# Projection loads of a fused attention and FFN block in one queue, with a quarter of two rotary tables loaded and spread on chip

### Which function is being tuned?

```python
z = x @ w_in[l]                                  # q, k, v | pool | gates
q = apply_rope(heads(z[..., :o0]), cos, sin)     # 8 heads of 64
k = apply_rope(heads(z[..., o0:o1]), cos, sin)
v = heads(z[..., o1:o2])
...
# apply_rope: t1, t2 are the halves of a head, cos and sin have 32 columns
concatenate([t1 * cos - t2 * sin, t2 * cos + t1 * sin], axis=-1)
...
y_attn = moba_attention(q, k, v) @ w_branch_attn   # own block and top 3 past blocks of 256 keys
y_pool = multiscale_pool(u_pool, ...) @ w_branch_pool
x = layer_norm(ALPHA * x + (g_attn * y_attn + g_pool * y_pool) @ w_out)
x = layer_norm(ALPHA * x + conv_ffn(x))            # gated MLP with a causal convolution
```

### Which lines change?

All loads of the projections go through GpSimd's queue, in the order in which they are used. For chunks 0 and 1 only rows 0 to 31 of each rotary table are loaded, and ScalarE (cosine) and VectorE (sine) copy them to the other three groups of 32 rows. The tile of x for chunk 1 is loaded as two halves without waiting for the first half of chunk 0; the pairs of chunks 0 and 1 run their matmuls over the first half of the contraction and then over the second, and for the first four heads the key and query pairs of chunk 1 run together, both over the first half and then both over the second (4 banks). The two scratch sets for the products now alternate from pair to pair. The load of AM waits for the second weight tile. One copy of a single column on ScalarE is added at the start.

```diff
@@ -488,17 +488,28 @@
         ld(ropeS[i][:], ropeS_d[:, c * 512:(c + 1) * 512], after)
 
 
+    def rope_first(c):
+        for t_, d_ in ((ropeC, ropeC_d), (ropeS, ropeS_d)):
+            ld_cast(t_[c][0:32, :], d_[0:32, c * 512:(c + 1) * 512])
+
+    def rope_spread(c):
+        for k in range(1, 4):
+            act(ropeC[c][32 * k:32 * k + 32, :], ropeC[c][0:32, :], AF.Copy)
+            cp("dve", ropeS[c][32 * k:32 * k + 32, :], ropeS[c][0:32, :])
+
     ld_cast(wqk[0][:], wqk_d[0])
     for i in range(2):
         ld_cast(xc[0][:, 4 * i:4 * i + 4, :], xT_d[0][:, 4 * i:4 * i + 4, :])
-    rope_load(0, [wqk[0][:]])
-    ld(small[:], small_d)
+        if i == 0:
+            rope_first(0)
+    ld_cast(small[:], small_d)
     ld_cast(wqk[1][:], wqk_d[1])
-    ld_cast(xc[1][:], xT_d[1], [xc[0][:, 0:4, :]])
+    rope_first(1)
+    for i in range(2):
+        ld_cast(xc[1][:, 4 * i:4 * i + 4, :], xT_d[1][:, 4 * i:4 * i + 4, :])
     ld_cast(wqk[2][:], wqk_d[2])
     ld_cast(wqk[3][:], wqk_d[3])
-    rope_load(1, [xc[0][:, 4:8, :]])
-    ld(AM[:], am_d)
+    ld(AM[:], am_d, [wqk[1][:]])
     ld_cast(wv[:], wv_d)
     ld_cast(wu[:], wu_d)
     ld_cast(wpool[:], wpool_d)
@@ -508,10 +519,12 @@
     ld_cast(identb[:], ident_d)
     memset("dve", uh[:], 0.0)
     memset("pool", mhalf[:], -0.5)
+    act(rs[:, 0:1], uh[:, 0, 0:1], AF.Copy)
     for i in range(2):
         memset("dve", qc[i][64:72, :, :], 0.0)
         memset("dve", kmbd[i][:], 0.0)
     memset("dve", Vp[:].rearrange("p t r c -> p (t r) c")[:, :, 64:128], 1.0)
+    rope_spread(0)
 
 
     def late_loads():
@@ -532,56 +545,77 @@
         for e in due:
             e[1]()
 
-    def rope_pair(c, w, st, tq):
+    def rope_pairs(c, pairs):
         rC, rS = ropeC[1 if c == 1 else 0], ropeS[1 if c == 1 else 0]
-        for hf in range(2):
-            b = nbank()
-            for dt in range(8):
-                mm(b[:, :], wqk[w // 2][:, hf, dt, :], xc[c][:, dt, :], dt == 0, dt == 7)
-                if dt % 4 == 3:
-                    yield 4
-            if hf == 0:
-                tt("dve", tq[0][:], b[:, :], rC[:], ALU.mult)
-                tt("dve", tq[1][:], b[:, :], rS[:], ALU.mult)
-            else:
-                tt("dve", tq[2][:], b[:, :], rS[:], ALU.mult)
-                tt("pool", st[:, 0, :], tq[0][:], tq[2][:], ALU.subtract)
-                tt("dve", tq[3][:], b[:, :], rC[:], ALU.mult)
-                tt("pool", st[:, 1, :], tq[1][:], tq[3][:], ALU.add)
-            tile_end()
-
-    def kq_early(c, g, kind):
+        bk = {}
+        for d0, d1 in (((0, 4), (4, 8)) if c < 2 else ((0, 8),)):
+            for p, (w, st, tq, fin) in enumerate(pairs):
+                for hf in range(2):
+                    if d0 == 0:
+                        bk[p, hf] = nbank()
+                    b = bk[p, hf]
+                    for dt in range(d0, d1):
+                        mm(b[:, :], wqk[w // 2][:, hf, dt, :], xc[c][:, dt, :], dt == 0, dt == 7)
+                        if dt % 4 == 3:
+                            yield 4
+                    if d1 < 8:
+                        continue
+                    if hf == 0:
+                        tt("dve", tq[0][:], b[:, :], rC[:], ALU.mult)
+                        tt("dve", tq[1][:], b[:, :], rS[:], ALU.mult)
+                    else:
+                        tt("dve", tq[2][:], b[:, :], rS[:], ALU.mult)
+                        tt("pool", st[:, 0, :], tq[0][:], tq[2][:], ALU.subtract)
+                        tt("dve", tq[3][:], b[:, :], rC[:], ALU.mult)
+                        tt("pool", st[:, 1, :], tq[1][:], tq[3][:], ALU.add)
+                    tile_end()
+                if d1 == 8:
+                    fin()
+
+    hs_n = [0]
+
+    def kq_early(c, *gks):
         cs = slice(c * 512, (c + 1) * 512)
-        yield from rope_pair(c, 4 * g + 2 * kind, hst[g][kind][:, :, cs], tqs[c])
-        if kind == 0:
-            defer(3, lambda: kmeans(c, g, hst[g][0][:, :, cs]))
-            defer(5, lambda: kmeans_bd(c, g))
-        if c == 0:
-            return
-        for hf in range(2):
-            for hh in range(4):
-                h = 4 * g + hh
-                src = hst[g][kind][hh * 32:(hh + 1) * 32, hf, :]
-                ps_ = slice(hf * 32, (hf + 1) * 32)
-                if kind == 0:
-                    mv_sb(kh[ps_, h, 0:1024], src)
-                else:
-                    mv_sb(qall[ps_, :, h, :], src.rearrange("p (c n) -> p c n", c=2))
+
+        def fin(g, kind):
+            if kind == 0:
+                defer(3, lambda: kmeans(c, g, hst[g][0][:, :, cs]))
+                defer(5, lambda: kmeans_bd(c, g))
+            if c == 0:
+                return
+            for hf in range(2):
+                for hh in range(4):
+                    h = 4 * g + hh
+                    src = hst[g][kind][hh * 32:(hh + 1) * 32, hf, :]
+                    ps_ = slice(hf * 32, (hf + 1) * 32)
+                    if kind == 0:
+                        mv_sb(kh[ps_, h, 0:1024], src)
+                    else:
+                        mv_sb(qall[ps_, :, h, :], src.rearrange("p (c n) -> p c n", c=2))
+
+        pairs = []
+        for g, kind in gks:
+            pairs.append((4 * g + 2 * kind, hst[g][kind][:, :, cs], tqs[hs_n[0] % 2], (lambda g, kind: lambda: fin(g, kind))(g, kind)))
+            hs_n[0] += 1
+        yield from rope_pairs(c, pairs)
 
...
@@ -705,12 +739,15 @@
             done.add(("R", c))
 
 
-        for i, (c, g, kind) in enumerate(((0, 0, 0), (0, 0, 1), (1, 0, 0), (1, 0, 1),
-                                          (0, 1, 0), (1, 1, 0), (0, 1, 1), (1, 1, 1))):
-            yield from kq_early(c, g, kind)
-            if i == 0:
-                ts("dve", hb[:], bgate, 0.5, None, ALU.mult)
-                ts("dve", ps0[:], pscale[:, 0:1], 0.5, None, ALU.mult)
+        yield from kq_early(0, (0, 0))
+        ts("dve", hb[:], bgate, 0.5, None, ALU.mult)
+        ts("dve", ps0[:], pscale[:, 0:1], 0.5, None, ALU.mult)
+        yield from kq_early(0, (0, 1))
+        rope_spread(1)
+        yield from kq_early(1, (0, 0), (0, 1))
+        for g, kind in ((1, 0), (1, 1)):
+            yield from kq_early(0, (g, kind))
+            yield from kq_early(1, (g, kind))
         rope_load(2)
         for r in range(4):
             yield from v_tile(0, r)
```

More of the change, by code:

```diff
@@ L571, in kq_pair @@
     def kq_pair(c, g, kind):
         st = kst if kind == 0 else qst[g]
[L573 to L581, removed]
@@ L582, in kq_pair, with fin @@
-        if kind == 0:
-            defer(3, lambda: kmeans(c, g, st))
-            defer(5, lambda: kmeans_bd(c, g))
+        def fin():
+            for hf in range(2):
+                for hh in range(4):
+                    h = 4 * g + hh
+                    src = st[hh * 32:(hh + 1) * 32, hf, :]
+                    if kind == 0:
+                        mv_sb(kh[hf * 32:(hf + 1) * 32, h, c * 512:(c + 1) * 512], src)
+                    else:
+                        mv_sb(qc[c % 2][hf * 32:(hf + 1) * 32, h, :], src)
+            if kind == 0:
+                defer(3, lambda: kmeans(c, g, st))
+                defer(5, lambda: kmeans_bd(c, g))
@@ L586, in kmeans @@
+        yield from rope_pairs(c, [(4 * g + 2 * kind, st, tqs[1 if c == 3 and kind == 1 else 0], fin)])
     def kmeans(c, g, st):
```

### Where does the old version spend its time?

One profiled execution on the slowest core, in us unless ns is written; L12 is line 12 of the kernel. 1 busy time (PEld: TensorE's weight loads), 2 busy tenths in 40 slices (PEclk: granted clock), 3 DMA queues, 4 the chain that ended last, 5 costly groups with the idle time before them and its releaser, 6 DMA issues.

```text
span 984.3 us, 16898 instructions; the slowest of 8 cores (974.1 to 984.3 us)
## 1 busy us (share of the span) xinstructions
PE 934.5 (95%) x4992; PEld 473.7 (48%) x4992; DVE 581.6 (59%) x1066; ACT 454.6 (46%) x832; POOL 224.2 (23%) x227
## 2 busy tenths in 40 slices
PE   3878998999999999899999999999999999999996
PEld 1334555566666664344444444444444444444442
DVE  4368956464433332465468778762777666664756
ACT  0146676667777762145545465652003555554000
POOL 3354555421111122244412323220000000000000
PEclk9989999999999999999999999999999999999999
DMA  8963110323212149853367573599233544440221
GB/s 135 174 138 73 34 34 12 78 55 64 60 34 55 34 102 162 154 160 97 108 117 156 135 140 81 95 223 171 105 111 109 122 71 84 70 84 0 97 97 65
DMA packets 31386, 95.73 MB, mean 97 GB/s; under 512 B 4864, under 2 KB 8448, under 8 KB 30528
## 3 DMA queue, kind: packets, MB, share of 16 engines
q0 software_dynamic: 12384, 52.37, 31.8%
q1 hardware_dynamic: 18912, 42.28, 13.4%
HBM read 125.89 MB, written 16.78 MB: 145 GB/s over the span
## 4 chain that ended last, share of the span: by engine, by line
PE 81%; DMA 7%; DVE 5%; issue 4%; ACT 1%; POOL 1%; DVEq 0%; SPq 0%; ACTq 0%; POOLq 0%
PE ps L416 81%; DMA wm<-wm 3%; DMA ropeS<-ropeS 3%; DMA xT<-xT 1%; DVE t L436 1%; DVE cbuf L449 1%; DVE hT L436 1%; POOL P L436 1%; DVE row L449 1%; PE ps L420 1%; ACT cbuf L433 1%; ACT abuf L433 0%; DVE PT L818 0%; DVE kmbd L599 0%; DVE row L436 0%
## 5 line engine op out<-in xcount | busy, mean ns | idle before, releaser
L416 PE MATMUL ps<-x1T,wgu 128*128 128x512 bf16 x1408 | 310.9, 379 | 4.3 <-DVE hT L436 2.2
L416 PEld LDWEIGHTS ps<-x1T,wgu 128*128 128x128 bf16 x1408 | 137.2, 98 | 171.3 <-issue 8.3
L449 DVE SCALAR_TENSOR_TENSOR cbuf<-abuf,small,cbuf 128x512 f32<-128x512 f32 x176 | 145.1, 825 | 100.3 <-ACT cbuf L433 89.8
L433 ACT ACTIVATE PT<-ps 128x512 bf16<-128x512 f32 (+1 forms) x288 | 154.1, 572 | 86.4 <-PE ps L416 80.3
L416 PE MATMUL ps<-xT,wm 128*128 128x512 bf16 x512 | 127.1, 381 | 4.4 <-DMA wm<-wm 4.4
L416 PE MATMUL ps<-PT,Vp 128*128 128x256 bf16 (+1 forms) x584 | 106.2, 265 | 4.4 <-DVE PT L818 4.3
L416 PE MATMUL ps<-q,k 72*128 72x256 bf16 x576 | 107.7, 268 | 0.1
L433 ACT ACTIVATE abuf<-ps 128x512 f32<-128x512 f32 x88 | 52.3, 595 | 109.6 <-PE ps L416 109.6
L407 POOL DMA_DIRECT2D wgu<-wgu x44 | 23.9, 543 | 293.3 <-PE ps L416 285.6
L416 PE MATMUL ps<-xT,wqk 128*128 128x512 bf16 x256 | 65.6, 399 | 19.5 <-DMA xT<-xT 18.4
L436 POOL TENSOR_TENSOR mix<-m,m 128x512 bf16<-128x512 f32 x32 | 41.6, 1299 | 179.5 <-DVE m L449 175.1
(11 more groups left out here) (102 smaller groups left out, 1024.9 us busy)
## 6 DMA issues: line engine op xcount, KB each, us to landing
wgu<-wgu POOLq DMA_DIRECT2D x44, 512.0 KB, 6.2
wm<-wm POOLq DMA_DIRECT2D x16, 768.0 KB, 7.7
xres<-x SPq DMA_DIRECT2D x16, 512.0 KB, 5.3
x1s<-row SPq DMA_DIRECT2D x16, 512.0 KB, 2.9
row<-x1s SPq DMA_DIRECT2D x16, 512.0 KB, 8.5
out<-row SPq DMA_DIRECT2D x32, 256.0 KB, 2.0
xT<-xT POOLq DMA_DIRECT2D x3, 1024.0 KB, 11.1
wda<-wd POOLq DMA_DIRECT2D x5, 512.0 KB, 8.4
```

The source lines that it names most:

```text
L416: S.op("pe", lambda e: e.matmul(out, lhsT, rhs, start=start, stop=stop), reads=[lhsT, rhs], writes=[out])
L433: S.op("act", lambda e: e.activation(out=out, in_=in_, func=func, **kw), reads=rd, writes=[out])
L449: S.op(eng, lambda e: e.scalar_tensor_tensor(out=out, in0=in0, scalar=scalar, in1=in1, op0=op0, op1=op1), reads=rd, writes=[out])
```

### What were the times without the change?

| what | us |
|---|---|
| time, median of 3 runs | 984.43 (984.25 to 984.48) |
| the profiled execution | 985.91 |
| span of its slowest core (core 4) | 984.3 |
| spans of all cores | 974.1 to 984.3 |
| TensorE busy on core 4 | 934.5 (95%) |
| VectorE busy | 581.6 (59%) |
| ScalarE busy | 454.6 (46%) |
| GpSimd busy | 224.2 (23%) |
| TensorE's share of the chain that ended last | 81% |
| DMA's share of that chain | 7% |

### Faster or slower?

Faster: a run takes 1.1% less time than it did.

The changed kernel takes 974.2 us (median of 971.86, 974.20 and 974.54), the kernel before 984.45 us beside it on the same chip: a ratio of 0.9889, with a 95% interval of 0.9869 to 0.9908. That is 10.2 us less, against 8.5 forecast.

A forecast was written before the change was run, and what follows sets the result against it. The first 65 us were taken as bound by transfers and waiting rotary work, then TensorE. Terms -3.6 - 5.1 + 0.8 and about -1 came near -9 us, counted as 8.5: 976.0 us, range 971.5 to 982.0.

The forecast's parts named there:

- TensorE's waits of 3.6 us for chunk 1 of x and of 5.1 us for the bank go: Start-up, before attention: x's chunk 1 arrives earlier and VectorE keeps pace, so idle times of 3.64 and 5.12 us vanish.
- Cost of 0.8 us, as tables stand ahead of the second half of x's chunk 0: Start-up: 128 KB of tables stand before that half, so TensorE ends chunk 0's 32 matmuls some 0.8 us later.
- About 1 us from faster matmuls: After the long bank wait: about -1 us, because four matmuls there took 1.86 us where 16 others took 3.61.
- Later stages give half a us back: After the start-up: the sum near -9 us is counted as 8.5, as later stages may give a little back.
- The price of the bytes, 3.4 us of transfer: First 75 us: dropping three quarters of four 256 KB tables, 0.77 MB, saves about 3.4 us at 226 KB per us.
- The 226 KB per us of the forecast: Sync engine's queue: 3.41 MB moved in 20.1% of 75 us, the rate used to price table bytes and k/q moves.
- The strongest way to the other side: Start-up: k and q moves, 2 MB, delay wu some 9 us; attention waits past 66 us, 987 us; slower chance 0.09.

### Why was the prediction right, and where it was off?

The main cause: before the change, VectorE's rotary multiplications stood waiting for tables of 256 KB, of which the last landed 23.6 to 27.4 us after its issue, so everything behind them ran late, and TensorE waited at the end for a PSUM bank that ScalarE, at the end of that chain, had not emptied (1.9 to 5.1 us by core; none after). Loading a quarter of each table removes this by itself. Put alone into the kernel before, with queues and order as they were, it takes 0.78% off the time (ratio 0.9922, 0.9906 to 0.9937) of the 1.11% that the whole change gives (0.9889, 0.9869 to 0.9908), and attention begins at 55.9 us instead of 63.6, with the whole change at 54.5.

- *The forecast of 976.0 us, range 971.5 to 982.0.* Measured 974.2 us. The direction and the stage were right: attention begins 9.1 us earlier on the mean core, and in eight variants what follows it takes 913.2 to 914.7 us. That the sum came so near is luck in part. It was read from core 4 and made -8.9 us; there attention began 10.8 us earlier. Two waits that the sum did not have cost 3.0 us (1.2 for a weight tile, 1.8 for a move of q), and gains that it did not have, or had too small, gave 4.9 (2.0 in the waits for x, 1.1 in those for VectorE, 1.8 in faster matmuls).

- *TensorE's waits of 3.6 us for chunk 1 of x and of 5.1 us for the bank go.* Of the first, 0.2 us is left on core 4 (up to 1.5 on another), of the second nothing on any core. With chunk 1 loaded whole and the contraction undivided again in the changed kernel, a wait of 0.99 to 3.35 us for it returns (and 1.22 to 2.65 us for the second half of chunk 0, now at most 1.25) and attention begins 2.0 us later, so the halves are worth about that much. In the four variants with quarter tables, and in both that load whole tables in GpSimd's queue of cast loads, no core waits for the bank.

- *Cost of 0.8 us, as tables stand ahead of the second half of x's chunk 0.* This term came to nothing. On the slowest cores that half landed at 17.5 us instead of 16.5, 1.0 us later, but with the contraction taken by halves TensorE had run eight matmuls by then, where it had run four, and its wait fell from 1.65 to 0.91 us.

- *About 1 us from faster matmuls.* Right in kind and too small on the slowest core of before. Core 4 began attention 10.8 us earlier (66.1 to 55.3 us), while its waits shrank from 24.6 us (18.4 for x, 5.1 for the bank, 1.1 for VectorE) to 16.6 (13.6 for x, 1.2 for a weight tile, 1.8 for q), by 8.0. The other 2.8 us are matmuls that ran faster. The forecast counted the four behind the bank's wait, 0.8 us (1.86 to 1.03; granted clock 0.50 from 64.4 to 66.1 us). It left out those behind the wait of 3.64 us for x: 64 took 15.34 us, some 1.4 more than at the pace of after, where 80 take 17.43 (granted clock 0.57 from 28.8 to 32.0 us, and 1.00 from 17 to 54 us after). The clock still falls on that core behind the new wait of 1.84 us for q: 0.86 from 54 to 66 us, with attention under way.

- *Later stages give half a us back.* They did not; the part behind the start is 1.5 us shorter in the profiled executions, with the largest step on core 4, from 918.2 to 913.2 us. No run isolates this.

- *The price of the bytes, 3.4 us of transfer.* With whole tables in the changed order attention begins 2.4 us later and the ratio is 0.9927 instead of 0.9889, so the size is about right for that order. But as a measure of what the cut does it misses the point: in the sync engine's queue, where the tables stood before, the cut shortens a table's landing from some 25 us to 10 and moves attention by 7.7 us. There the tables of the slowest core had come 6.8 to 9.3 us apart beside the cast loads: from the first to the last, 18.8 to 43.9 us, that queue moved 0.86 MB and the cast queue 3.41 MB, so 34 and 136 KB per us. The 226 KB per us of the forecast is a rate per busy time of the engines, not what the queue got. The Trainium skill, on its page "DMA: Bandwidth & Descriptors", section "Queues, rings and completion order", says that each DMA engine takes turns between the queues, a packet of several descriptors at a time. The traces agree on the turns: in the same stretch the two queues moved 614 and 620 packets, one for one, on average of 1.4 and 5.5 KB. Whether such a packet is several descriptors, no trace shows. The cut to 32 rows takes three quarters of a table's packets as well as of its bytes, and no run parts the two.

- *The order of the queue.* The prediction did not part it from the bytes. It is a second way to the same end, and adds nothing measurable to the first. Whole tables in order, alone in the kernel before, begin attention at 59.9 us and took 977.05 and 978.16 us (about 0.5% less). With quarter tables, small constants and AM left in the sync engine's queue and all else as changed, the ratio is 0.9896 (0.9878 to 0.9915): the same as with them in order.

- *The strongest way to the other side: the moves of k and q meet the weight loads and hold up wu by 9 us, 987 us.* The meeting took place: the moves' median landing rose from 6.4 and 7.9 us to 13.1. But wu landed earlier than before (48.1 us, was 51.6), as it was issued 6.6 us earlier. What was held up was q: attention waits 0.3 to 1.9 us for a move of it. This is what ends the start now.

The halves seem to have a second effect that the prediction did not have: the runs that have them also have the tables of the sync engine's queue sooner. The change without its two table parts (chunk 1 of x by halves without its wait, joined pairs, alternating scratch sets, early copy) still gave 0.52% (0.9948, 0.9932 to 0.9964), more than a hidden wait should. In it the sine table of chunk 1, still whole and in that queue, landed some 5 us sooner than before. The packets point to the reason: on core 4 from 17 to 28 us the cast queue moved 1.47 MB in 406 packets, where before it moved 1.48 MB in 265, and the sync engine's queue, one for one, 412 instead of 263, or 0.55 MB instead of 0.35. The quarter tables agree: in that queue, on one chip, the sine table of chunk 1 landed 7.4 to 8.2 us after its issue with the halves and 9.5 to 10.3 without.

What stays open: no run changes the size of the packets alone, or parts it from the missing wait in front of chunk 1 of x, so how much of the 0.52% is theirs is not shown. The alternating scratch sets and the early copy were not tried alone either; with quarter tables and chunk 1 of x whole, the variant that has both and the order is no shorter (0.9928, 0.9909 to 0.9947) than the one that has none of them (0.9922).

### What carries over to other kernels?

Where a short load in one queue runs beside a long backlog in another, look at what each of its consumers waited for, and cut the load's bytes before moving it: data that repeats itself across partitions can be loaded once and copied on chip, here for 0.4 to 1.4 us per copy on an engine that had been waiting. Look at the packets of the backlog too: where two queues take turns one for one, as here (614 and 620 packets, 0.86 and 3.41 MB), the queue with the smaller packets gets the smaller share. Two remedies for the same wait don't add up, so try each alone. And when a start-up stage is followed by one that a single engine carries, one number, the time of the first instruction of the second stage, tells what each variant is worth.

### What did the runs show that was not expected?

- The copies of 32 x 512 elements on VectorE took 0.42 us each in the first set (1.32 us for three) and up to 1.38 us in the second (2.92 us for three at 26.39 us), while GpSimd was adding from 25.91 to 28.6 us. The second set took 2.9 us also with chunk 1 of x loaded whole and with the quarter tables in the sync engine's queue, and 2.3 to 2.9 with them alone in the kernel before, each time beside such additions. That GpSimd is the cause was not tested.
- The sync engine spends 5.2 to 5.8 us on the issue of eight moves of 64 KB, so the 32 moves of k and q alone take about 22 us of its queue; with the landing of 13.3 us, the last one that attention waits for is on the chain.
- TensorE's waits cost clock as well: on core 4 about a quarter of the gain up to attention (2.8 of 10.8 us) is matmuls that ran faster, 1.4 us of it behind the wait for chunk 1 of x and 0.8 behind the bank. The four behind the wait for the bank took 1.86 us, four at the same place after the change 1.03 us, near the ratio of TensorE's two levels, 1.2 and 2.4 GHz.
